# Two weight chunks loaded before the last expert rows, three more buffers in the row ring, and the order of two small steps

## The chip, the cores and the metric

The kernel runs on one core of one Trainium2 chip. The metric is the device time of one execution in microseconds (us). Of the kernel before there are three timed runs and one profiled run.

## The reference, cut to what matters

Two networks run one after the other on 256 tokens of width 1024, in float32. The change touches the second one only, in its two latent layers:

```python
for l in range(DEPTH):                       # DEPTH = 2
    ...
    hx = modulate(x, sh1, s1)                # rms(x) * (1 + s1) + sh1
    q, k, v, u = split_cols(hx @ w_in[l])    # w_in[l]: 1024 x 1792
    ...                                      # attention, conformer convolution
    x = x + g1 * merge_groups(o_attn, o_conv, beta_attn[l], beta_conv[l], w_o[l])
    x = x + g2 * peer(modulate(x, sh2, s2), peer_wq[l], peer_keys[l], peer_u[l], peer_v[l])

def peer(h, w_pq, sub_keys, u_tab, v_tab):
    ...                                      # 8 heads x 16 experts of 16384 for each token
    u = jnp.take(u_tab, ec, axis=0)
    act = jax.nn.gelu(jnp.einsum('cd,ced->ce', hc, u), approximate=False)
    v = jnp.take(v_tab, ec, axis=0)
    return jnp.einsum('ce,ced->cd', (act * wc).astype(h.dtype), v)
```

So each token fetches 128 expert pairs (a row of `u` and the row of `v` beside it, 8 KB together) in each layer.

## The kernel before, in words

**Tiling.** The 256 tokens are two tiles (t = 0, 1) of 128 partitions. In a latent layer the picks of both tiles are served one after the other: step n = 0 to 255 is pick n of tile 0 up to 127, and of tile 1 from 128 on. Below such a step is a *row*. One row is one indirect DMA of 128 x 2048 float32 words (1.05 MB), issued by GpSimd (POOL) from line 2895 of the kernel before. VectorE (DVE) takes the dot product of its `u` half with the tokens (line 2841). ScalarE (ACT) makes the coefficient and a scaled identity (lines 2782 to 2789). TensorE (PE) adds the `v` half into PSUM with four matmuls (line 2705), and counts the row as used in `scaled_rows_used`.

**The ring.** Rows land in buffers that other stages have left. `SLOT_FROM_TO` gives each buffer the steps in which it takes part, and `ring_plan` hands each row the buffer that was longest unused. POOL issues row n when the row that had the buffer before (`follows`) is used. Before the change that is row n - 13 from step 80 on and row n - 10 from step 186 on. A buffer's first row waits for what `free` says of it. `W` is the weight buffer of four slots. The ring holds both halves of slots 0, 2 and 3, and both halves of slot 1, of which the second is no part of any weight chunk.

**The seam.** The projection `hx @ w_in` of the next latent layer uses four chunks in `W`: chunk 0 (512 columns, 2.10 MB), chunk 1 (256 columns, 1.05 MB), chunks 2 and 3 (512 each). SyncE (SP) loads them in `latent_sp` with `first_load`, behind a wait that row 255 has landed (`pair_in(sp, l, 255)`) and behind each chunk's own wait for the last use of its slot. PE projects in the order (chunk 0, tile 0), (chunk 1, tile 0), (chunk 0, tile 1), (chunk 1, tile 1), and then the convolution inputs from chunks 2 and 3 for both tiles at once. Ahead of the i-th of these, `TURNS2` may put the *turn* of a tile: PE transposes the normalised tile (line 588), and ACT writes it with scale and shift into `XT` (line 958, eight activations). Tile 0's turn of layer 1 stands within the last rows of layer 0. Tile 1's norm needs the finished sums: DVE adds them onto `X` (lines 2829, 2830), sums the squares (1241), ACT takes the root (949, in `stream_act_head`), and DVE scales (1257). ACT also copies each projection out of PSUM (line 983).

**Layer 0.** The same code, `stream_pe_in` and `stream_act_in`, runs at the start of latent layer 0, where tile 1's norm comes from the end of the first network.

**Queues.** Each engine works through its own instructions in order. The row DMAs are all in POOL's queue, the weights in SP's.

Of the kernel before, what the change touches and what calls it, by code (L numbers as in the profile page):

```python
# [28 lines left out]
D = 1024  # L29
S = 256  # L30
TT = S // P
DK = D // P
# [13 lines left out]
QH, KVH = 8, 2  # L46
QW, KVW = QH * HD, KVH * HD
# [5 lines left out]
EH, EK, TOPK = 8, 128, 16  # L53
PICKS = EH * TOPK
# [6 lines left out]


(SLOT_ROWS, SLOT_G, SLOT_PROJ, SLOT_KV, SLOT_QKT, SLOT_PROBS, SLOT_W0B, SLOT_W1B, SLOT_W0A, SLOT_W1A,
 SLOT_W2A, SLOT_W2B, SLOT_W3A, SLOT_W3B) = range(14)
SLOT_FROM_TO = [(0, 72), (0, 180), (0, 256), (0, 180), (0, 256), (0, 180), (0, 256), (0, 256), (24, 256), (24, 256),
                (76, 256), (76, 256), (76, 256), (76, 256)]
SLOTS_OF_CHUNK = [(SLOT_W0A, SLOT_W0B), (SLOT_W1A,), (SLOT_W2A, SLOT_W2B), (SLOT_W3A, SLOT_W3B)]


Fetch = namedtuple("Fetch", ["slot", "turn", "follows"])  # L70
# [131 lines left out]
def program(nc, A, out):  # L202
    with ExitStack() as ctx:
# [183 lines left out]
        def pair_slot(n):  # L387
            slot = ROW_AT[n].slot
            if slot < SLOT_W0B:
                return B["EARLY"][slot]  # L390
            i, half = {SLOT_W0B: (0, 1), SLOT_W1B: (1, 1), SLOT_W0A: (0, 0), SLOT_W1A: (1, 0),
                       SLOT_W2A: (2, 0), SLOT_W2B: (2, 1), SLOT_W3A: (3, 0), SLOT_W3B: (3, 1)}[slot]
            return W[:, i, half * 2 * D:(half + 1) * 2 * D]
# [116 lines left out]
        def stream_buffers(ph, latent):  # L510
            B = {}
            B["KTC"] = KV[:, 0:L * KVH * S].rearrange("p (l h s) -> p l h s", l=L, h=KVH)
            B["VC"] = KV[:, L * KVH * S:KV_WORDS].rearrange("p (l t n) -> p l t n", l=L, t=TT)
            B["QR"] = sbuf("QR", [P, TT, QW + 2 * KVW], at=ph)
            B["T1"] = PROD[:, 0:TT * 320].rearrange("p (t n) -> p t n", t=TT)
            B["QKT"] = sbuf("QKT", [P, 2 * D], at=ph)
            B["QT"] = B["QKT"][:, 0:D].rearrange("p (k s) -> p k s", k=QH // 2)
            B["KT"] = B["QKT"][:, D:2 * D].rearrange("p (h s) -> p h s", h=KVH)
            B["V"] = sbuf("V", [P, 2 * TT, KVW], at=ph)
            if latent:  # L520
                B["SCALE"] = sbuf("SCALE", [P, NSCALE, P], at=ph)
# [24 lines left out]
            B["KEYS"] = B["PROJ2"][:, 0:1024]
            if latent:
                B["EARLY"] = [AR[:, 2 * D:4 * D], G[:, 0:2 * D], B["PROJ2"][:, 0:2 * D], KV[:, 0:2 * D],
                              B["QKT"][:], AR[:, 4 * D:6 * D]]
            B["TI"] = sbuf("TI", [P, 2 * EH, TOPK], U32, at=ph)  # L550
            B["TF"] = sbuf("TF", [P, 2 * EH, TOPK], at=ph)
            B["BV"] = sbuf("BV", [P, EH, TOPK], at=ph)
            B["BJ"] = sbuf("BJ", [P, EH, TOPK], U32, at=ph)
            B["J"] = sbuf("J", [P, 2, PICKS], U32, at=ph)
            B["JF"] = sbuf("JF", [P, 2, PICKS], at=ph)
            B["EI"] = sbuf("EI", [P, 2 + TT, PICKS], at=ph)
            return B
# [32 lines left out]
                groups.at["xT", t, j, "bank"] = b  # L590

        PROJ2_ORDER = [(c, t) for t in range(TT) for c in range(2)]
        TURNS2 = {0: 0, 1: 1}

        def stream_pe_in(pe, s, banks, groups, B, beside=None, first=0, turned=0):

# [370 lines left out]
        def bank_for(act, s, groups):  # L967

            def bank(*name):
                act.wait_ge(s.groups_done, groups.of(*name))  # L970
                return groups.at[name + ("bank",)]

            return bank

        def stream_act_in(act, s, groups, B, nk, beside=None, left=False, turned=0, rooted=0):
            bank = bank_for(act, s, groups)

            for i, (c, t) in enumerate(PROJ2_ORDER):
                o, n = ((0, 512), (512, 256))[c]
# [1562 lines left out]
        KS = AR[:, 2 * D:4 * D].rearrange("p (t d) -> p t d", t=TT)  # L2542
        KGATE = AR[:, 4 * D:5 * D]
        KVS = AR[:, 5 * D:5 * D + TT * 2 * KVW].rearrange("p (t n) -> p t n", t=TT)
        KD = AR[:, 6 * D:6 * D + TT * 2 * KVW].rearrange("p (t h c d) -> p t h c d", t=TT, h=KVH, c=2)
        KW = CT

        def keys_pe_cols(pe, s, banks, groups, B):
# [105 lines left out]
        with ExitStack() as ph:  # L2654
# [55 lines left out]
            def latent_sp(sp):  # L2710
                for l in range(L):
# [15 lines left out]
                    if l + 1 < L:  # L2727
                        sp.wait_ge(s.rot_ready, 2)
                        small_load(sp, l + 1, 0)
                        pair_in(sp, l, TT * PICKS - 1)  # L2730
                        for c in range(WS):
                            sp.wait_ge(s.scaled_rows_used, max(LAST_USE[i] for i in SLOTS_OF_CHUNK[c]) + 1)
                            first_load(sp, c, L + l + 1)
                sp.dma_start(FG[:], A["final_g_2"].rearrange("(o n) -> o n", o=1).to_broadcast([P, D])).then_inc(final_loaded, 16)
# [135 lines left out]
            def latent_pool(pool):  # L2870
                for l in range(L):
# [6 lines left out]
                            SLOT_W0B: [(s.groups_done, groups.of("product", "Y", 1, 0))], SLOT_W1B: [(s.groups_done, groups.of("product", "Y", 1, 1))],  # L2878
                            SLOT_W0A: [(s.groups_done, groups.of("product", "O", 1, 0))], SLOT_W1A: [(s.groups_done, groups.of("product", "O", 1, 1))],
                            **{i: [(s.groups_done, groups.of("pq", 1, 1))] for i in (SLOT_W2A, SLOT_W2B)},  # L2880
                            **{i: [(s.groups_done, groups.of("pq", 1, 3))] for i in (SLOT_W3A, SLOT_W3B)}}

                    for n in range(TT * PICKS):
                        t, m = divmod(n, PICKS)
# [134 lines left out]
```

## Time and profile before

| | us |
|---|---|
| median of 3 runs | 2949.33 |
| lowest, highest | 2945.37, 2960.22 |
| the profiled execution, own time | 2948.2 |
| its span | 2946.0 |
| PE busy | 2458.4 (83%) |
| DVE busy | 2102.6 (71%) |
| POOL busy | 1121.5 (38%) |
| ACT busy | 818.3 (28%) |

The span is what the profiler saw between the first and the last instruction. All times in the rows below count from the span's start. In the profile's slices the DMA engines move some 420 GB/s through the two stretches of expert rows of the latent layers, which are about 1450 to 2112 us and 2280 to 2915 us. Between the two lies the seam.

### The profile page before, as it was taken

How to read it: one execution, taken by the hardware profiler on the slowest of the kernel's cores; microseconds unless marked ns; L12 is line 12 of the kernel's file. 1: busy time of each engine (PE TensorE's matmuls, PEld its weight loads, DVE VectorE, ACT ScalarE, POOL GpSimd, SP SyncE). 2: the span in 40 equal slices, each digit the busy share in tenths (PEclk: the TensorE clock that was granted, in tenths of full speed). 3: DMA queues.
4: the chain of work that ended last, by engine and by line, in shares of the span. 5: the costliest groups of instructions: out<-in, count | busy, mean ns of one | idle time of the engine just before them, and what ended most of it. 6: DMA issues, size and time to landing. Idle time of an engine off the chain costs nothing.

```text
span 2946.0 us, 27822 instructions
## 1 busy us (share of the span) xinstructions
PE 2458.4 (83%) x8610; PEld 1392.9 (47%) x8610; DVE 2102.6 (71%) x4478; ACT 818.3 (28%) x2274; POOL 1121.5 (38%) x1121
## 2 busy tenths in 40 slices
PE   6996897988888899989789877869798888877776
PEld 3664364755536476656445423324375444333322
DVE  1659479888775978888687777765456877777654
ACT  1231111000001100012454434334323444433443
POOL 1100344766552576643133433334120333333332
PEclk9988887999988799989899999989998999999999
DMA  8359999999997999983399999999930999999997
GB/s 337 149 185 347 375 414 357 385 411 413 406 387 275 362 383 410 406 327 139 133 400 420 420 420 421 420 419 400 384 122 17 401 420 420 420 420 420 420 420 319
DMA packets 183478, 1038.89 MB, mean 353 GB/s; under 512 B 26971, under 2 KB 28978, under 8 KB 99876
## 3 DMA queue, kind: packets, MB, share of 16 engines
q0 software_dynamic: 147456, 805.37, 67.6%
q1 hardware_dynamic: 35292, 230.38, 19.8%
q8 instruction: 70, 1.15, 0.2%
q10 hardware_dynamic: 584, 1.36, 0.1%
q14 instruction: 76, 0.62, 0.1%
HBM read 1032.60 MB, written 4.44 MB: 352 GB/s over the span
## 4 chain that ended last, share of the span: by engine, by line
DMA 34%; PE 31%; DVE 21%; issue 6%; POOL 4%; ACT 3%; SPq 0%; ACTq 0%; DVEq 0%; POOLq 0%
DMA W<-in_peer_uv,IDX 15%; PE PS L340 13%; PE PS L2705 12%; DMA ROWS<-in_peer_uv,IDX 5%; DVE ROWS L1351 3%; DMA ROWS<-in_peer_uv,COEF 3%; DMA QKT<-in_peer_uv,IDX 3%; DMA PROJ<-in_peer_uv,IDX 3%; POOL ROWS L2534 3%; DVE ROWS L2326 3%; DMA ROWS<-in_peer_uv,IDXV 2%; PE PS L2137 1%; PE PS L478 1%; DMA G<-in_peer_uv,IDX 1%; DVE PROD L2339 1%
## 5 line engine op out<-in xcount | busy, mean ns | idle before, releaser
L2705 PE MATMUL PS<-W,SCALE 128*128 128x512 f32 x1216 | 569.6, 610 | 83.0 <-ACT SCALE L2789 81.2
L2841 DVE CUSTOM_DVE_ANT_0 W<-W,PS 128x1024 f32<-128x1024 f32 x304 | 368.3, 1220 | 270.2 <-DMA W<-in_peer_uv,IDX 267.8
L2895 POOL DMA_INDIRECT W<-in_peer_uv,IDX x304 | 290.4, 955 | 421.0 <-PE PS L2705 367.1
L2705 PEld LDWEIGHTS PS<-W,SCALE 128*128 128x128 f32 x1216 | 223.1, 193 | 409.6 <-issue 408.6
L2534 POOL DMA_INDIRECT ROWS<-in_peer_uv,IDX x206 | 221.2, 1074 | 402.6 <-DVE IDX L1648 150.6
L2127 PE MATMUL PS<-XT,W 128*128 128x256 f32 x1408 | 307.3, 379 | 0.0
L2127 PEld LDWEIGHTS PS<-XT,W 128*128 128x128 f32 x1408 | 267.8, 190 | 45.5 <-issue 10.1
L2782 ACT ACTIVATE DOT<-DOT 128x1 f32<-128x1 f32 x512 | 103.4, 202 | 611.6 <-DVE DOT L2841 591.8
L340 PE MATMUL PS<-W,XT 128*128 128x512 f32 (+2 forms) x576 | 230.9, 559 | 25.0 <-issue 17.8
L340 PE MATMUL PS<-XT,W 128*128 128x128 f32 (+1 forms) x1344 | 218.5, 323 | 3.7 <-ACT XT L1071 3.7
L2789 ACT ACTIVATE SCALE<-C,COEF 128x128 f32<-128x128 f32 x512 | 205.6, 402 | 48.0 <-PE PS L2705 1.0
L340 PEld LDWEIGHTS PS<-XT,W 128*128 128x128 f32 x1344 | 200.9, 194 | 26.8 <-issue 6.7
L2326 DVE CUSTOM_DVE_ANT_0 ROWS<-ROWS,PS 128x1024 f32<-128x1024 f32 x154 | 182.3, 1218 | 39.7 <-DMA ROWS<-in_peer_uv,IDX 32.9
L340 PEld LDWEIGHTS PS<-W,XT 128*128 128x128 f32 x576 | 111.6, 204 | 142.2 <-issue 130.3
L2705 PE MATMUL PS<-G,SCALE 128*128 128x512 f32 x128 | 92.9, 867 | 94.2 <-ACT SCALE L2789 90.4
L2785 ACT ACTIVATE COEF<-DOT,WGT 128x1 f32<-128x1 f32 x512 | 150.8, 295 | 48.3 <-DVE WGT L1660 0.6
L2339 DVE SCALAR_TENSOR_TENSOR PROD<-ROWS,COEF,PROD 128x1024 f32<-128x1024 f32 x102 | 131.0, 1284 | 31.0 <-DMA ROWS<-in_peer_uv,COEF 20.3
L340 PE MATMUL PS<-W,CT 128*128 128x512 f32 x320 | 147.1, 617 | 6.9 <-ACT CT L1122 4.1
L2534 POOL DMA_INDIRECT ROWS<-in_peer_uv,COEF x102 | 114.9, 1126 | 55.1 <-DVE PROD L2339 29.2
L2895 POOL DMA_INDIRECT ROWS<-in_peer_uv,IDX x48 | 45.4, 945 | 237.4 <-DVE EI L1650 179.0
L2705 PE MATMUL PS<-PROJ,SCALE 128*128 128x512 f32 x192 | 107.4, 687 | 28.7 <-ACT SCALE L2789 28.7
L2339 DVE SCALAR_TENSOR_TENSOR H<-ROWS,COEF,H 128x1024 f32<-128x1024 f32 x81 | 104.0, 1284 | 23.6 <-DMA ROWS<-in_peer_uv,IDXV 16.9
(411 smaller groups left out, 3838.8 us busy)
## 6 DMA issues: line engine op xcount, KB each, us to landing
W<-in_w_up SPq DMA_DIRECT2D x44, 1024.0 KB
W<-in_w_in SPq DMA_DIRECT2D x21, 2048.0 KB, 11.1
W<-in_w_mod SPq DMA_DIRECT2D x7, 4096.0 KB, 12.7
W<-in_w_down SPq DMA_DIRECT2D x22, 1024.0 KB
W<-in_peer_wq SPq DMA_DIRECT2D x6, 2048.0 KB, 9.2
W<-in_w_o SPq DMA_DIRECT2D x6, 2048.0 KB, 9.8
W<-in_w_out SPq DMA_DIRECT2D x4, 2048.0 KB, 10.3
ROWS<-in_w_mod SPq DMA_DIRECT2D x5, 1024.0 KB, 11.7
```

Of the source, the lines that this page charges most:

```text
L340: ins = nc.tensor.matmul(PS[:, b, cols[0]:cols[1]], lhs(k), rhs(k), start=start and k == 0, stop=stop and k == n_k - 1)
L1351: ins = nc.vector.scalar_tensor_tensor(B["U"][:, j, :], B["PAD"][:, j, k:k + S], tap, B["U"][:, j, :], ALU.mult, ALU.add)
L2127: ins = nc.tensor.matmul(PS[:, 2 * r + half, j * S:(j + 1) * S], up_half(i, half)[:, k, j * P:(j + 1) * P], XT[:, k, :], start=(k == 0), s ...
L2326: nc.vector.tensor_tensor_reduce(beside_slot(l, m), beside_slot(l, m), h, 1.0, 0.0, ALU.mult, ALU.add, DOT[:, 0, m:m + 1]).then_inc(beside ...
L2339: nc.vector.scalar_tensor_tensor(total, slot, coef, total, ALU.mult, ALU.add).then_inc(beside_used, 1)
L2534: nc.gpsimd.indirect_dma_start(beside_slot(l, n), None, one_by_one, bass.IndirectOffsetOnAxis(index[:, n % PICKS:n % PICKS + 1], 0),).then ...
L2705: ins = nc.tensor.matmul(PS[:, SUMS2[t] + h, :], SCALE[:, n % NSCALE, :], v_of(n)[:, h * 512:(h + 1) * 512], start=m == 0, stop=m == PICKS ...
L2782: nc.scalar.activation(DOT[:, t, one], DOT[:, t, one], ACT.Gelu).then_inc(s.gelu_ready, 1)
L2785: nc.scalar.activation(COEF[:, t, one], DOT[:, t, one], ACT.Copy, scale=WGT[:, t, one]).then_inc(s.coef_ready, 1)
L2789: nc.scalar.activation(SCALE[:, n % NSCALE, :], ident, ACT.Copy, scale=COEF[:, t, one]).then_inc(s.scale_ready, 1)
L2841: nc.vector.tensor_tensor_reduce(u_of(n), u_of(n), h_of(t), 1.0, 0.0, ALU.mult, ALU.add, DOT[:, t, m:m + 1]).then_inc(s.rows_used, 1)
L2895: nc.gpsimd.indirect_dma_start(pair_slot(n), None, in_pairs, bass.IndirectOffsetOnAxis(IDX[:, t, m:m + 1], 0),).then_inc(pair_signal(fetch ...
```

## The change

It has five parts, listed here by what they do:

1. `W0A`, `W0B`, `W1A` and the buffer `PROJ` leave the ring at step 236. Chunks 0 and 1 are issued by SP as soon as the last rows in their slots are used (row 228 for slot 0, row 229 for slot 1), ahead of the wait for row 255. Chunks 2 and 3 stay behind it.
2. Three parts of the `ROWS` buffer join the ring: `QPT` from step 100, `SC0` and `SC1` from step 232. Each waits for the work that used it last.
3. The planner then gives other distances: row n - 14 from step 101 on, n - 11 from step 191 to 231, and n - 9 from step 239 on (before: 13, 10, 10).
4. `KD`, a small buffer of the key step in layer 0, moves to a place that is not in the ring.
5. In both latent layers tile 1's turn stands ahead of the third projection and no longer ahead of the second, and ACT's root for tile 1 stands ahead of its first copy.

```diff
-SLOT_FROM_TO = [(0, 72), (0, 180), (0, 256), (0, 180), (0, 256), (0, 180), (0, 256), (0, 256), (24, 256), (24, 256),
-                (76, 256), (76, 256), (76, 256), (76, 256)]
+SLOT_FROM_TO = [(0, 72), (0, 180), (0, 236), (0, 180), (0, 256), (0, 180), (0, 236), (0, 256), (24, 236), (24, 236),
+                (76, 256), (76, 256), (76, 256), (76, 256), (100, 256), (232, 256), (232, 256)]
+EARLY_CHUNKS = 2
...
+                B["LATE"] = [AR[:, 6 * D:8 * D], AR[:, 0:2 * D], AR[:, 2 * D:4 * D]]
...
-        TURNS2 = {0: 0, 1: 1}
+        TURNS2 = {0: 0, 2: 1}
...
             bank = bank_for(act, s, groups)
+            if rooted < turned:
+                root(act, s, 1, 1, 1.0 / D, 1)
+                rooted = TT
...
-        KD = AR[:, 6 * D:6 * D + TT * 2 * KVW].rearrange("p (t h c d) -> p t h c d", t=TT, h=KVH, c=2)
+        KD = AR[:, 5 * D + TT * 2 * KVW:6 * D].rearrange("p (t h c d) -> p t h c d", t=TT, h=KVH, c=2)
...
                         small_load(sp, l + 1, 0)
-                        pair_in(sp, l, TT * PICKS - 1)
                         for c in range(WS):
+                            if c == EARLY_CHUNKS:
+                                pair_in(sp, l, TT * PICKS - 1)
                             sp.wait_ge(s.scaled_rows_used, max(LAST_USE[i] for i in SLOTS_OF_CHUNK[c]) + 1)
                             first_load(sp, c, L + l + 1)
...
+                            SLOT_QPT: [(s.groups_done, groups.of("ps", 1, 3, 1))],
+                            **{i: [(s.picks_ready, TT * EH)] + ([(s.groups_done, groups.of("kxT", DK // 2 - 1))] if l == 0 else [])
+                               for i in (SLOT_SC0, SLOT_SC1)}}
```

On SP, at the seam of the two latent layers, the four chunk loads stand so before (`W<-in_w_in`; 128x4096 is a chunk of 512 columns, 128x2048 the one of 256; `row_landed0` is the signal of row 255):

```order
L380 DMA G<-in_ln_g 128x512
L380 DMA G<-in_ln_b 128x512
L361 DMA W<-in_w_in 128x4096 [waits scaled_rows_used_0,row_landed0]
L361 DMA W<-in_w_in 128x2048 [waits scaled_rows_used_0]
L361 DMA W<-in_w_in 128x4096 [waits scaled_rows_used_0] x2
```

and so after:

```order
L381 DMA G<-in_ln_g 128x512
L381 DMA G<-in_ln_b 128x512
L362 DMA W<-in_w_in 128x4096 [waits scaled_rows_used_0]
L362 DMA W<-in_w_in 128x2048 [waits scaled_rows_used_0]
L362 DMA W<-in_w_in 128x4096 [waits scaled_rows_used_0,row_landed0]
L362 DMA W<-in_w_in 128x4096 [waits scaled_rows_used_0]
```

The order of SP's DMAs is the same. The wait for row 255 has moved from the first chunk to the third.

On PE, behind the last row of layer 0, there stood before (`W,XT` of 512 columns is chunk 0, of 256 columns chunk 1; `C,CT` are the transposes of tile 1):

```order
L2705 MATMUL PS<-QKT,SCALE 128x512
L340 MATMUL PS<-W,XT 128x512 [waits sums_added_0,first_loaded0,xT_ready_1]
L340 MATMUL PS<-W,XT 128x512 x7
L588 MATMUL PS<-C,CT 128x128 [waits cols_ready_1,norm_ready_1]
L588 MATMUL PS<-C,CT 128x128 x3
L588 MATMUL PS<-C,CT 128x128 [waits xT_ready_1]
L588 MATMUL PS<-C,CT 128x128 x3
L340 MATMUL PS<-W,XT 128x256 [waits xT_ready_1,first_loaded1]
L340 MATMUL PS<-W,XT 128x256 x7
L340 MATMUL PS<-W,XT 128x512 [waits sums_added_0,xT_ready_1]
```

and there stand after:

```order
L2712 MATMUL PS<-W,SCALE 128x512
L341 MATMUL PS<-W,XT 128x512 [waits sums_added_0,first_loaded0,xT_ready_1]
L341 MATMUL PS<-W,XT 128x512 x7
L341 MATMUL PS<-W,XT 128x256 [waits cols_ready_1,first_loaded1]
L341 MATMUL PS<-W,XT 128x256 x7
L592 MATMUL PS<-C,CT 128x128 [waits xT_ready_1,norm_ready_1]
L592 MATMUL PS<-C,CT 128x128 x3
L592 MATMUL PS<-C,CT 128x128 [waits xT_ready_1]
L592 MATMUL PS<-C,CT 128x128 x3
L341 MATMUL PS<-W,XT 128x512 [waits sums_added_0,xT_ready_1]
```

The projection with chunk 1 for tile 0 has moved from behind the transposes of tile 1 to ahead of them. The projection behind the transposes is now one that reads tile 1's own `XT`.

On ACT, behind the last row's activations, there stood before (`rt<-st` is the root, `XT<-PS` the turn):

```order
L983 COPY PROJ_2<-PS 128x512 [waits groups_done_1]
L949 ACT_TABLE_LOAD
L949 ACTIVATE rt<-st,eps 128x1 [waits stat_ready_1]
L958 ACTIVATE XT<-PS,MODC 128x128 [waits groups_done_1,cols_ready_1]
L958 ACTIVATE XT<-PS,MODC 128x128 x3
```

and there stand after:

```order
L953 ACT_TABLE_LOAD
L953 ACTIVATE rt<-st,eps 128x1 [waits stat_ready_1]
L990 COPY PROJ_2<-PS 128x512 [waits groups_done_1]
L990 COPY PROJ_2<-PS 128x256 [waits groups_done_1]
L962 ACTIVATE XT<-PS,MODC 128x128 [waits groups_done_1,cols_ready_1]
```

The root and its table load have moved ahead of the first copy.

## Rows read from the trace of the kernel before

**Rows 1.** Windows: start:end, length, busy of five engines, PEclk, DMA share, GB/s.
```profile
1510.00:2030.00 520.00, 421.44 (x1099) 191.54 (x1098) 379.86 (x938) 210.36 (x651) 193.49 (x202) 0.93 1.01 420
2030.00:2040.00 10.00, 10.00 (x25) 4.36 (x24) 6.30 (x15) 8.55 (x26) 5.16 (x6) 1.00 0.83 300
2040.00:2104.00 64.00, 53.20 (x127) 21.64 (x126) 34.02 (x61) 30.73 (x90) 22.70 (x24) 0.97 1.01 418
...
2340.00:2920.00 580.00, 472.57 (x1177) 203.47 (x1175) 408.16 (x987) 236.50 (x735) 218.28 (x231) 0.94 1.01 420
```

**Rows 2.** Timeline of POOL: start, duration, engine, line, operation, [idle before, releaser].
```profile
2020.54 0.93 POOL L2895 DMA_INDIRECT W<-in_peer_uv,IDX  x1 [0.75 <-PE PS L2705]
2030.93 0.94 POOL L2895 DMA_INDIRECT W<-in_peer_uv,IDX  x1 [9.47 <-PE PS L2705]
...
2091.55 0.94 POOL L2895 DMA_INDIRECT QKT<-in_peer_uv,IDX  x1 [1.03 <-PE PS L2705]
```

**Rows 3.** Timeline of SP at the end of layer 0's rows.
```profile
2055.32 0.43 SPq L380 DMA_DIRECT2D G<-in_ln_b  x1
2112.36 2.07 SPq L361 DMA_DIRECT2D W<-in_w_in  x4
```

**Rows 4.** Timeline of PE at the seam.
```profile
2114.85 1.95 PE L2705 MATMUL PS<-QKT,SCALE 128*128 128x512 f32 x4 [0.51 <-ACT SCALE L2789]
2120.14 8.52 PE L340 MATMUL PS<-W,XT 128*128 128x512 f32 x16 [3.34 <-issue]
2131.93 1.09 PE L588 MATMUL PS<-C,CT 128*128 128x128 f32 x8 [3.27 <-DVE CT L1257]
```

**Rows 5.** Timeline of DVE at the seam.
```profile
2112.36 1.22 DVE L2841 CUSTOM_DVE_ANT_0 QKT<-QKT,PS 128x1024 f32<-128x1024 f32 x1 [1.24 <-DMA QKT<-in_peer_uv,IDX]
...
2119.51 1.22 DVE L1241 CUSTOM_DVE_ANT_0 PROD<-X 128x1024 f32<-128x1024 f32 x1
...
2131.12 0.75 DVE L1257 TENSOR_SCALAR CT<-X,ri 128x1024 f32<-128x1024 f32 x1
```

**Rows 6.** Timeline of ACT at the seam.
```profile
2128.70 0.58 ACT L983 COPY PROJ<-PS 128x512 f32<-128x512 f32 x1 [13.99 <-PE PS L340]
...
2132.69 2.90 ACT L958 ACTIVATE XT<-PS,MODC 128x128 f32<-128x128 f32 x8 [1.80 <-PE PS L588]
2138.21 0.37 ACT L983 COPY PROJ<-PS 128x256 f32<-128x256 f32 x1 [2.62 <-PE PS L340]
2145.07 0.58 ACT L983 COPY PROJ<-PS 128x512 f32<-128x512 f32 x1 [6.50 <-PE PS L340]
```

**Rows 7.** Windows within the seam, columns as in rows 1.
```profile
2120.10:2124.00 3.90, 3.86 (x6) 1.83 (x7) 0.63 (x2) 0.00 (x0) 0.00 (x0) 0.63 1.07 456
...
2133.00:2136.40 3.40, 3.40 (x11) 2.64 (x10) 0.00 (x0) 2.59 (x8) 3.20 (x6) 0.54 0.77 314
...
2138.20:2145.00 6.80, 6.80 (x17) 2.98 (x16) 0.00 (x0) 0.37 (x1) 4.29 (x8) 1.00 0.00 0
```

**Rows 8.** Timeline of PE, two rows of layer 0 behind a pause.
```profile
1476.02 1.96 PE L2705 MATMUL PS<-ROWS,SCALE 128*128 128x512 f32 x4 [2.37 <-ACT SCALE L2789]
...
1959.14 3.65 PE L2705 MATMUL PS<-PROJ,SCALE 128*128 128x512 f32 x4 [2.70 <-ACT SCALE L2789]
```

**Rows 9.** Timeline of PE at the start of layer 0.
```profile
1304.32 1.97 PE L588 MATMUL PS<-C,CT 128*128 128x128 f32 x8 [6.45 <-DVE CT L1257]
...
1348.05 1.47 PE L334 MATMUL PS<-C,QR 128*128 128x128 f32 x12
```

**Rows 10.** Timeline of ACT at the start of layer 0.
```profile
1297.91 0.58 ACT L983 COPY PROJ<-PS 128x512 f32<-128x512 f32 x1 [4.04 <-PE PS L340]
...
1305.53 2.90 ACT L958 ACTIVATE XT<-PS,MODC 128x128 f32<-128x128 f32 x8 [5.78 <-PE PS L588]
1310.30 0.37 ACT L983 COPY PROJ<-PS 128x256 f32<-128x256 f32 x1 [1.87 <-PE PS L340]
```

**Rows 11.** Timeline of DVE at the start of layer 0.
```profile
1345.17 0.29 DVE L1336 COPY V<-KV 128x256 f32<-128x256 f32 x1
```

More of the change, by code:

```diff
@@ L63 @@
 (SLOT_ROWS, SLOT_G, SLOT_PROJ, SLOT_KV, SLOT_QKT, SLOT_PROBS, SLOT_W0B, SLOT_W1B, SLOT_W0A, SLOT_W1A,
- SLOT_W2A, SLOT_W2B, SLOT_W3A, SLOT_W3B) = range(14)
-SLOT_FROM_TO = [(0, 72), (0, 180), (0, 256), (0, 180), (0, 256), (0, 180), (0, 256), (0, 256), (24, 256), (24, 256),
-                (76, 256), (76, 256), (76, 256), (76, 256)]
+ SLOT_W2A, SLOT_W2B, SLOT_W3A, SLOT_W3B, SLOT_QPT, SLOT_SC0, SLOT_SC1) = range(17)
+SLOT_FROM_TO = [(0, 72), (0, 180), (0, 236), (0, 180), (0, 256), (0, 180), (0, 236), (0, 256), (24, 236), (24, 236),
+                (76, 256), (76, 256), (76, 256), (76, 256), (100, 256), (232, 256), (232, 256)]
 SLOTS_OF_CHUNK = [(SLOT_W0A, SLOT_W0B), (SLOT_W1A,), (SLOT_W2A, SLOT_W2B), (SLOT_W3A, SLOT_W3B)]
+EARLY_CHUNKS = 2
 Fetch = namedtuple("Fetch", ["slot", "turn", "follows"])
@@ L390, in pair_slot @@
                 return B["EARLY"][slot]
+            if slot >= SLOT_QPT:
+                return B["LATE"][slot - SLOT_QPT]
             i, half = {SLOT_W0B: (0, 1), SLOT_W1B: (1, 1), SLOT_W0A: (0, 0), SLOT_W1A: (1, 0),
@@ L2880, in latent_pool @@
                             **{i: [(s.groups_done, groups.of("pq", 1, 1))] for i in (SLOT_W2A, SLOT_W2B)},
-                            **{i: [(s.groups_done, groups.of("pq", 1, 3))] for i in (SLOT_W3A, SLOT_W3B)}}
+                            **{i: [(s.groups_done, groups.of("pq", 1, 3))] for i in (SLOT_W3A, SLOT_W3B)},
+                            SLOT_QPT: [(s.groups_done, groups.of("ps", 1, 3, 1))],
+                            **{i: [(s.picks_ready, TT * EH)] + ([(s.groups_done, groups.of("kxT", DK // 2 - 1))] if l == 0 else [])
+                               for i in (SLOT_SC0, SLOT_SC1)}}
                     for n in range(TT * PICKS):
```

## The prediction

> **What bounds the kernel now.** I read the GB/s and share columns of the windows first, since the change moves loads. In layer 0's rows the DMA engines are full: share 1.01 at 420 GB/s over 520 us, 418 in the last 64 us before the ring runs out, and 420 again over 580 us of layer 1's rows [rows 1]. The reader is to see one hole, 2030 to 2040, at 300 GB/s. A row is 1.05 MB, so at 420 GB/s it costs 2.5 us, and 256 of them set the length of each row stretch. PE, DVE and ACT only follow. POOL's timeline explains the hole: it issued one row at 2020.54, waited 9.47 us for PE and issued the next at 2030.93 [rows 2]. From there to the last issue at 2091.55 I count 29 issues, so the one at 2030.93 is row 227, and in the old ring row 227 follows row 217.
>
> Then the timelines of the seam. The last row is taken by DVE at 2112.36 and by PE until 2114.85 + 1.95 = 2116.80 [rows 4, 5]. SP issues all four chunks at 2112.36, though its last small load was out at 2055.32 + 0.43 = 2055.75 [rows 3]. PE waits 3.34 us for chunk 0 until 2120.14. (The row calls the releaser "issue". PE's waits there are XT, old sums and chunk 0, and only chunk 0 was still on its way.) It projects for 8.52 us, waits another 3.27 us for DVE's norm of tile 1, and turns tile 1 at 2131.93 [rows 4]. The norm ran at 2131.12, though its sum of squares was done by 2119.51 + 1.22 = 2120.73 [rows 5]: ACT's root stood behind the copy at 2128.70 [rows 6]. From there PE is the bound: ACT's copies end a projection each, at 2138.21 (chunk 1, tile 0) and 2145.07 (chunk 0, tile 1) [rows 6].
>
> Last the clock. Behind each of the two waits TensorE is granted 0.63 and 0.54 of full speed, which is a mix of 1.2 and 2.4 GHz, and 1.00 in 2138 to 2145 [rows 7]. At 1.00 a 512-column projection takes 2145.07 - 2138.21 = 6.86 us, and behind the wait it took 8.52: 1.7 us lost. A pause of 2.70 us costs as much elsewhere (four matmuls in 3.65 us), while one of 2.37 us cost nothing (1.96 us) [rows 8].
>
> **The change, part by part.** *Early chunks.* They remove the 3.34 us wait, and with it the low clock behind it. But they add 2.10 + 1.05 = 3.15 MB to a transfer system that has no room before row 255: 3.15 MB / 420 GB/s = 7.5 us, by which row 255 lands later. Before, these bytes moved after the row stretch, when nothing else needed the DMA engines. That is the heart of the sum. Bounds: at least 0 (if chunks and rows did not compete), at most 7.5. I take 7.5, since every row of the stretch shows a full share. SP can issue chunk 0 once row 228 is used, and it is free at 2055.75, some 56 us before the old end, so both chunks are in place in time. Chunks 2 and 3 are needed only behind four projections (over 20 us) and stay covered.
>
> The Trainium skill has a rule on this ("DMA: Bandwidth & Descriptors", section "Issuing engines are not separate DMA queues"): transfers started by different engines end up on the same 16 DMA engines and interleave. It speaks against this change. By it the early chunks cost their 7.5 us. By the opposite they would be free and the first rival below would hold. The trace shows SP's chunks at about the same rate, 456 GB/s, that POOL's rows have, which agrees with one shared ceiling [rows 1, 7].
>
> *Deeper ring.* In the new plan row 227 follows row 216, the row whose use had released row 226 before, so it is issued at about 2021.5 and not 2030.93. The hole is (420 - 300) / 420 x 10 = 2.9 us wide; one more row in flight fills 2.5 of it. Bounds 0 and 2.9; I take 2.5. In all other windows there is no hole, so depth 14 for 13 earns nothing. Depth 9 for 10 at the end: the last row was issued at 2091.55 and taken at 2112.36, 20.8 us or eight rows of queue, so one row less in the queue still leaves the engines full. Cost 0; if that cover failed, a row of 2.5 us. The first row of `QPT` waits for the last key scores at step 89 while 12 rows are queued: nothing. `KD` moves at no cost: same instruction, other address.
>
> So row 255 comes 7.5 - 2.5 = 5.0 us later than now.
>
> *Turn and root.* After the change PE does (chunk 0, tile 0), (chunk 1, tile 0), turn, (chunk 0, tile 1). With the root first, the norm of tile 1 is ready about 5 us behind the last row, under the first projection, so the 3.27 us wait goes. But a new one comes: the projection behind the turn reads `XT` of tile 1, and ACT writes that until 2132.69 + 2.90 = 2135.59, which is 3.66 us after the turn began at 2131.93, 2.6 us after PE's transposes ended [rows 4, 6]. Before, (chunk 1, tile 0) lay over it. PE then has 1.1 us of work in 3.7 us, longer than the pause of 2.70 that lowered the clock [rows 8], so I charge the next projection 1.7 us (bounds 0 and 1.7).
>
> Seam from the last row's end to the end of (chunk 0, tile 1), now: 2145.07 - 2116.80 = 28.3 us. After: 6.86 + 3.43 (half, for 256 columns) + 3.66 + 6.86 + 1.7 = 22.5 us. Saved 5.8, with the first projection at full clock because PE comes to it straight from the row. If it ran low again, 1.7 less.
>
> *Start of layer 0.* The first projection ends at 1297.91, and tile 1's norm comes late whatever ACT does: PE waits 6.45 us for it until 1304.32 [rows 9, 10]. After, (chunk 1, tile 0) fills part of that wait. The turn stays at 1304.32, and the next projection starts when `XT` is there, 1305.53 + 2.90 = 1308.43, instead of 1310.30 [rows 10]: 1.9 us. The low clock of 1.7 us, now spent in the short projection and the turn, would fall into the long one: net 0.2 (bounds 0 and 1.9). PE leads DVE there by enough for this to pass on: DVE is done at 1345.46, PE turns q and k at 1348.05 [rows 9, 11].
>
> **Sum.** +5.0 - 5.8 - 0.2 = -1.0 us. The profiled execution took 2948.2 (span 2946.0 and 2.2 around it), so 2947.2; the median of the runs shown is 1.1 above it: **2948.3**. Layer 1's rows are full at 420 GB/s throughout [rows 1], so a shift in the seam passes to the end undiminished, and nothing there shrinks.
>
> **The rivals.**
> - *The early bytes are free.* Then the last row moves by -2.5 and not +5.0: 7.5 us better, 2940.8. For it: the share column is an average over 16 engines and could hide some room. Against: 420 GB/s is never passed by rows. Chance 0.10.
> - *The clock stays high in both new pauses.* 3.4 us better, 2944.9. For it: the pause of 2.37 without loss [rows 8]. Against: 2.70 with it, and little work around ours. Chance 0.15.
> - *Slower: the ring gives nothing back.* The place is the DMA queue between 2021 and 2040. If the earlier row 227 finds its bytes already covered, or the hole reopens elsewhere (PE is busy all 10 us of 2030 to 2040 and could again hold the ring), the whole 7.5 us stands against 5.8 + 0.2: +1.5, 2950.8, and with the first projection at low clock too 2952.5. It decides once less than 1.5 us of the hole is recovered. Chance 0.20.
> - *The change doesn't do what it says:* SP's chunks stay late, because another wait ahead of them holds. Then only turn and root act, under a wait for chunk 0 that stays: 2948 to 2949. Against: SP stood free from 2055.75 [rows 3]. Chance 0.05.
>
> **How the numbers follow.** The forecast has 0.50. Its neighbours reach from 2940.8 to 2952.5. Runs of the kernel before spread from 2945 to 2960, so I add 2 us above: 2941 to 2955. What a measurement of this kernel can tell from no change is about 0.5%, 14.7 us. No case comes near that on either side. For what I don't see I give 0.04 to each side, and 0.92 to no difference.
>
> **What would show it.** In the profile after: SP issues two chunk loads near 2056 and two more near 2117; POOL's 9.5 us wait before 2031 comes one row later and the hole at 2030 to 2040 shrinks to under 1 us; DVE takes row 255 near 2117.4; PE goes from the last row to the first projection within 0.5 us; that projection takes about 6.9 us; behind the transposes stands a wait for `XT` on ACT of about 2.6 us and then a granted clock near 0.5. Wrong would be: row 255 at 2110 (the bytes were free) or beyond 2120 (no recovery), a pause in layer 1's rows with ring distance 9, or a move of the span by over 8 us.

## The result, and the profile after

Over 42 runs of each the kernel after the change has a median of 2955.48 us (2948.08 to 2961.15), the kernel before 2947.88 us (2936.12 to 2960.22). The ratio is 1.0028 with a 95% interval of 1.0021 to 1.0035, which is +8.3 us (6.2 to 10.3). That is less than the 0.5% which the prediction calls a difference, but the median lies just outside the predicted range of 2941 to 2955 us, and the difference has the wrong sign: -1.0 us was forecast. The profiled execution took 2956.31 us (span 2954.1), 8.1 us more than that of before.

Read first the DMA share in the windows of the kernel after (columns as in [rows 1]):

```profile
1510.00:2030.00 520.00, 423.31 (x1092) 189.92 (x1092) 382.60 (x942) 212.66 (x658) 199.07 (x207) 0.92 1.01 420
2030.00:2040.00 10.00, 8.46 (x33) 5.85 (x32) 4.92 (x8) 4.25 (x15) 0.91 (x1) 1.00 0.99 412
2040.00:2050.00 10.00, 10.00 (x25) 4.43 (x24) 6.24 (x14) 8.82 (x23) 6.45 (x8) 1.00 0.97 371
...
2120.00:2128.00 8.00, 6.32 (x14) 2.03 (x12) 3.69 (x6) 3.15 (x11) 0.00 (x0) 1.00 0.25 105
2340.00:2920.00 580.00, 476.41 (x1182) 205.76 (x1180) 410.52 (x992) 238.29 (x740) 220.90 (x233) 0.93 1.01 420
```

The row stretches run at 420 GB/s as before. The hole of [rows 1] is about half as large: (420 - 412) and (420 - 371) over 10 us are together 1.4 us at full rate, against 2.9. (The window 2120 to 2128, with 105 GB/s, is the end of the stretch and is taken up further down.) POOL's timeline shows the row that the deeper ring issues ahead of the long wait, at 2028.70:

```profile
2028.70 0.94 POOL L2906 DMA_INDIRECT ROWS<-in_peer_uv,IDX  x1 [0.78 <-PE PS L2712]
2039.10 0.94 POOL L2906 DMA_INDIRECT W<-in_peer_uv,IDX  x1 [9.46 <-PE PS L2712]
```

At the seam, SP (one merged row for all four chunks: the two early ones are issued at 2063.94 and 2064.41, the other two at 2128.14 and 2128.51), then PE, DVE and ACT:

```profile
2063.94 65.00 SPq L362 DMA_DIRECT2D W<-in_w_in  x4
```

```profile
2130.64 1.95 PE L2712 MATMUL PS<-W,SCALE 128*128 128x512 f32 x4 [0.53 <-ACT SCALE L2797]
2132.43 10.48 PE L341 MATMUL PS<-W,XT 128*128 128x512 f32 x32
2142.75 1.04 PE L592 MATMUL PS<-C,CT 128*128 128x128 f32 x8
2146.41 10.59 PE L341 MATMUL PS<-W,XT 128*128 128x512 f32 x32 [2.62 <-ACT XT L962]
```

```profile
2128.14 1.22 DVE L2849 CUSTOM_DVE_ANT_0 W<-W,PS 128x1024 f32<-128x1024 f32 x1 [1.26 <-DMA W<-in_peer_uv,IDX]
...
2137.07 0.75 DVE L1264 TENSOR_SCALAR CT<-X,ri 128x1024 f32<-128x1024 f32 x1
```

```profile
2139.49 0.59 ACT L990 COPY PROJ<-PS 128x512 f32<-128x512 f32 x1 [2.65 <-PE PS L341]
...
2143.45 2.91 ACT L962 ACTIVATE XT<-PS,MODC 128x128 f32<-128x128 f32 x8
2153.58 0.59 ACT L990 COPY PROJ<-PS 128x512 f32<-128x512 f32 x1 [7.22 <-PE PS L341]
```

Both waits of PE in [rows 4] are gone, and the one for `XT` that the prediction named stands in their place. The end of (chunk 0, tile 1) has moved from 2145.07 [rows 6] to 2153.58, +8.5 us. But at the first turn of layer 0, ahead of every instruction that the prediction speaks of, the kernel after is already 5.6 us late:

```profile
1309.92 1.97 PE L592 MATMUL PS<-C,CT 128*128 128x128 f32 x8 [3.42 <-DVE CT L1264]
```

In [rows 9] that turn starts at 1304.32. So part of the loss has to be looked for earlier. Between the turn and the first row of layer 0 another 3.5 us are lost (DVE takes that row at 1462.20, against 1453.12 before); then the rows are 6.7 us longer and the seam 7.3 us shorter, and from ACT's copy of (chunk 0, tile 1) to the end both kernels take the same within 0.4 us. The first difference is at 50 to 70 us, in the context's projections. ACT there before:

```profile
51.79 0.58 ACT L983 COPY PROJ<-PS 128x512 f32<-128x512 f32 x1 [10.23 <-PE PS L340]
52.27 2.91 ACT L958 ACTIVATE XT<-PS,MODC 128x128 f32<-128x128 f32 x8
55.25 0.37 ACT L983 COPY PROJ<-PS 128x256 f32<-128x256 f32 x1
62.41 0.58 ACT L983 COPY PROJ<-PS 128x512 f32<-128x512 f32 x1 [6.79 <-PE PS L340]
```

and after:

```profile
50.29 0.59 ACT L990 COPY PROJ<-PS 128x512 f32<-128x512 f32 x1 [9.63 <-PE PS L341]
53.74 0.37 ACT L990 COPY PROJ<-PS 128x256 f32<-128x256 f32 x1 [2.87 <-PE PS L341]
54.01 2.91 ACT L962 ACTIVATE XT<-PS,MODC 128x128 f32<-128x128 f32 x8
66.95 0.59 ACT L990 COPY PROJ<-PS 128x512 f32<-128x512 f32 x1 [10.03 <-PE PS L341]
```

`stream_act_in` is also called by the context, with `turned=0`, and reads the same table `TURNS2`. So the change moves ACT's turn of tile 1 behind the copy of (chunk 1, tile 0) there as well, while PE's order stays, since it is called with `turned=TT`. In the kernel after PE then waits for `XT` a second time, at 57 us (the last two rows; the first is the kernel before, where PE runs through all 64 matmuls behind one wait):

```profile
41.62 24.20 PE L340 MATMUL PS<-W,XT 128*128 128x512 f32 x64 [3.47 <-ACT XT L958]
40.71 13.00 PE L341 MATMUL PS<-W,XT 128*128 128x512 f32 x32 [3.48 <-ACT XT L962]
56.98 13.39 PE L341 MATMUL PS<-W,XT 128*128 128x512 f32 x32 [3.27 <-ACT XT L962]
```

(chunk 0, tile 1) takes 66.95 - 56.98 = 10.0 us behind that wait, against about 7 at full clock. The window 57 to 71 has a granted clock of 0.80 (second row), against 1.00 in the kernel before (first row):

```profile
57.00:71.00 14.00, 14.00 (x54) 10.04 (x53) 2.98 (x2) 1.34 (x3) 0.00 (x0) 1.00 0.41 152
57.00:71.00 14.00, 14.00 (x36) 7.96 (x37) 0.12 (x1) 0.96 (x2) 0.00 (x0) 0.80 0.08 33
```

### The profile page after: what moved, and what is told of

Same layout as the page of the kernel before. It is cut to its first block, busy times and chain, and to the rows that moved or that the text cites. A ratio compares the mean times of both kernels' runs of the same rounds, so it can differ in the third digit from the quotient of the medians.

```text
span 2954.1 us, 27824 instructions
## 1 busy us (share of the span) xinstructions
PE 2466.3 (83%) x8610; PEld 1398.6 (47%) x8610; DVE 2102.9 (71%) x4478; ACT 818.9 (28%) x2274; POOL 1124.3 (38%) x1121
## 4 chain that ended last, share of the span: by engine, by line
DMA 33%; PE 31%; DVE 21%; issue 8%; POOL 4%; ACT 4%; SPq 0%; ACTq 0%; DVEq 0%; POOLq 0%
PE PS L341 13%; DMA W<-in_peer_uv,IDX 11%; PE PS L2712 11%; DMA ROWS<-in_peer_uv,IDX 6%; DMA QKT<-in_peer_uv,IDX 6%; DVE ROWS L1358 3%; DMA ROWS<-in_peer_uv,COEF 3%; POOL ROWS L2541 3%; DVE ROWS L2333 2%; DMA ROWS<-in_peer_uv,IDXV 2%; PE PS L2134 1%; PE PS L2144 1%; PE PS L481 1%; DMA G<-in_peer_uv,IDX 1%; DVE H L2346 1%
## 5 line engine op out<-in xcount | busy, mean ns | idle before, releaser
L2712 PE MATMUL PS<-W,SCALE 128*128 128x512 f32 x1112 | 551.6, 639 | 138.8 <-ACT SCALE L2797 138.5
L2849 DVE CUSTOM_DVE_ANT_0 W<-W,PS 128x1024 f32<-128x1024 f32 x278 | 335.3, 1220 | 218.3 <-DMA W<-in_peer_uv,IDX 211.5
L2906 POOL DMA_INDIRECT W<-in_peer_uv,IDX x278 | 267.0, 961 | 479.2 <-PE PS L2712 424.6
L2712 PEld LDWEIGHTS PS<-W,SCALE 128*128 128x128 f32 x1112 | 215.5, 203 | 455.6 <-issue 454.6
L2541 POOL DMA_INDIRECT ROWS<-in_peer_uv,IDX x206 | 220.8, 1072 | 408.8 <-DVE IDX L1655 149.0
L2333 DVE CUSTOM_DVE_ANT_0 ROWS<-ROWS,PS 128x1024 f32<-128x1024 f32 x154 | 182.1, 1218 | 41.7 <-DMA ROWS<-in_peer_uv,IDX 35.7
L2712 PE MATMUL PS<-ROWS,SCALE 128*128 128x512 f32 x336 | 169.0, 628 | 42.1 <-ACT SCALE L2797 34.5
L2906 POOL DMA_INDIRECT ROWS<-in_peer_uv,IDX x84 | 80.2, 955 | 288.9 <-DVE EI L1657 181.5
L2849 DVE CUSTOM_DVE_ANT_0 ROWS<-ROWS,PS 128x1024 f32<-128x1024 f32 x84 | 102.5, 1220 | 74.9 <-DMA ROWS<-in_peer_uv,IDX 74.4
L2712 PEld LDWEIGHTS PS<-ROWS,SCALE 128*128 128x128 f32 x336 | 62.5, 195 | 135.2 <-issue 135.0
## 6 DMA issues: line engine op xcount, KB each, us to landing
W<-in_w_out SPq DMA_DIRECT2D x4, 2048.0 KB, 10.3
```

The source lines that it names most:

```text
L2333: nc.vector.tensor_tensor_reduce(beside_slot(l, m), beside_slot(l, m), h, 1.0, 0.0, ALU.mult, ALU.add, DOT[:, 0, m:m + 1]).then_inc(beside ...
L2541: nc.gpsimd.indirect_dma_start(beside_slot(l, n), None, one_by_one, bass.IndirectOffsetOnAxis(index[:, n % PICKS:n % PICKS + 1], 0),).then ...
L2712: ins = nc.tensor.matmul(PS[:, SUMS2[t] + h, :], SCALE[:, n % NSCALE, :], v_of(n)[:, h * 512:(h + 1) * 512], start=m == 0, stop=m == PICKS ...
L2849: nc.vector.tensor_tensor_reduce(u_of(n), u_of(n), h_of(t), 1.0, 0.0, ALU.mult, ALU.add, DOT[:, t, m:m + 1]).then_inc(s.rows_used, 1)
L2906: nc.gpsimd.indirect_dma_start(pair_slot(n), None, in_pairs, bass.IndirectOffsetOnAxis(IDX[:, t, m:m + 1], 0),).then_inc(pair_signal(fetch ...
```

## The experiments

Each kernel was timed in five rounds beside the kernel before. The us in the headings are the ratio minus one times the median of before, with the 95% interval. "Change, context kept", "change, seam only", "context's turn alone" and the first "early root at the seam" were timed on another chip than the rest, each beside the kernel before on the same chip. From each profile I took four lengths: the context's (chunk 0, tile 1) copy on ACT; DVE's first row of layer 0 to row 255; row 255 to ACT's copy of (chunk 0, tile 1) at the seam; and the span.

| kernel | context copy at | row 0 to row 255 | row 255 to copy | span |
|---|---|---|---|---|
| before | 62.41 | 659.24 | 32.71 | 2946.0 |
| renumbered semaphores | 62.70 | 657.99 | 31.32 | 2936.0 |
| context's turn alone | 68.55 | 658.95 | 29.59 | 2950.9 |
| turn and root alone | 67.60 | 658.86 | 32.90 | 2953.6 |
| change, late chunks | 67.40 | 658.69 | 32.66 | 2955.0 |
| the change | 66.95 | 665.94 | 25.44 | 2954.1 |
| loads alone | 63.12 | 666.99 | 26.04 | 2956.9 |
| change, context kept | 61.81 | 667.31 | 27.13 | 2948.6 |
| change, seam only | 61.88 | 665.99 | 27.12 | 2948.2 |
| early root at the seam | 60.69 | 660.01 | 28.71 | 2941.8 |
| the same again | 61.51 | 658.70 | 28.99 | 2941.5 |
| turn and root at the seam | 62.23 | 659.04 | 30.94 | 2940.4 |
| root, chunk 0 early | 61.70 | 663.62 | 22.55 | 2940.8 |
| root, chunks 0, 1 early | 61.97 | 667.05 | 22.55 | 2944.4 |

The column of spans shows why one profile is not enough: "before" and "renumbered semaphores" have the same instructions and differ by 10 us, 6.7 of it ahead of layer 0. In the ten profiles whose context is as before, the turn at the start of layer 0 lies anywhere between 1297.62 and 1314.73 us; the latest is "loads alone", whose profile is 10.9 us longer than that of before while its timings are not. So the 5.6 us between the two profiles above prove nothing by themselves, and what the context costs is read from the timings. The three lengths are steadier. What comes behind them is steady too: from the copy to the end it is 797.5 to 801.4 us in all fourteen, so what happens at the seam passes to the end, within that scatter, as the prediction assumed.

**Renumbered semaphores: 0.0 us (-3.8 to +4.1).**

```diff
-        pair_landed = [sem(f"pair_landed{i}") for i in range(FRESH)]
+        pair_landed = [sem(f"pair_landed{i}") for i in range(FRESH + 3)]
```

> The kernel before with three more semaphores that nothing uses, declared where the change declares its three, so that every later semaphore has the number that it has after the change; no instruction is added or moved. In the two profiles the kernel after was already 5.6 us late at 1283 us, ahead of its first changed instruction. Theory 1 (those 5.6 us are the scatter of one execution against another): the same as before within 2 us, and the turn at the start of layer 0 between 1303 and 1311 us by chance. Rival (the numbering of the semaphores costs time in the first 1283 us): 4 to 6 us slower than before, turn near 1310 in the profile.

The numbering costs nothing that can be seen. The turn came at 1297.65, earlier than the 1303 to 1311 expected, so chance alone moves it by more than the 5.6 us in question. Scatter was no full answer either, as the next kernel shows.

**Turn and root alone: +9.1 us (5.6 to 13.0).** Kernel before, with the `TURNS2` line and the early root of the change.

> The kernel before with the moved turn and the early root alone; ring and chunk loads as before. Theory 1: start of layer 0 +0.7 us (as the profile after showed), at the seam PE still waits about 3.3 us for chunk 0, then 8.5 + 3.4 + 3.7 + 7 to 8 us, so the end of (chunk 0, tile 1) about 1 to 2 us earlier than before; in all -1 to 0 us. Rival (the turn's new place, with its wait for XT in both layers, is what costs): 3 us or more slower than before.

The rival is right in its number and wrong in its place (the edit moves the context's turn as well). The seam is as long as before (32.90), and the context copy is 5 us late, as after the change.

**Loads alone: +0.9 us (-3.2 to +5.0).** Kernel after, with `TURNS2` and root as before.

> The changed kernel with turn and root where they were; early chunks and deeper ring kept. Theory 1 (the early bytes cost 7.5 us at the last row and the ring gives back only 1.5, and the longer tail of the last rows adds about 1.5): last row 6 to 8 us later, at the seam 3.3 us of waiting and 1.7 us of low clock saved, root wait kept: +2 to +4 us. Rival (the loads cost little, the turn costs): within 1 us of before.

The interval holds the rival (within 1 us) and theory 1 (+2 to +4 us) alike. The lengths refute the rival's reason: the rows are 8 us longer than 658.97, the mean of the seven profiles with the old ring and late chunks, and the seam gives 6.7 back against the kernel before.

**Change with late chunks: +4.7 us (1.2 to 8.3).**

```diff
-EARLY_CHUNKS = 2
+EARLY_CHUNKS = 0
```

> The changed kernel with all four chunks issued behind row 255 again (EARLY_CHUNKS 0); deeper ring, turn and root as changed. Theory 1 (the bytes cost, the ring gives 1.5 us): last row 1.5 us earlier than before, DMA tail as before, chunk wait of 3.3 us at the seam back: -3 to -1 us against before, 8 to 11 us better than the changed kernel. Rival (the ring plan itself, its other rows or the semaphores of the new slots, costs the time): slower than before by 4 us or more although no byte goes early.

I had expected it faster than before, since I still charged the early loss to scatter. It contains the context's turn. What it settles is the ring. Row 0 to row 255 is 658.69 us, against the 658.97 of the old ring: the new ring gives 0.3 us, less than the scatter of those seven (657.99 to 660.01).

**Change with the context kept: +2.1 us (-1.8 to +6.2).** In `stream_act_in`:

```diff
+            turns = {0: 0, 1: 1} if rooted else TURNS2
...
-                if i in TURNS2 and TURNS2[i] >= turned:
+                if i in turns and turns[i] >= turned:
...
```

> The changed kernel, but in the context's input projections ScalarE turns tile 1 ahead of the copy of (chunk 1, tile 0) as before (the change's table of turns is read by the context as well). Theory 1 (the change moves that turn too; TensorE then waits 3.3 us for XT and runs low behind it, +4.5 us at 62 us, and this passes to the end): (chunk 0, tile 1) of the context near 62.5 instead of 67, total 4 to 5.5 us less than the changed kernel, so +2.5 to +4 us on before. Rival (hidden later, as the search of the context has slack): as the changed kernel, +7.5 us.

**Change at the seam only: +1.2 us (-2.4 to +5.0).** The same with the old order in layer 0 too, and the root early only at the seam.

> The changed kernel, with the moved turn and the early root at the seam between the layers alone; context and layer 0 as before; early chunks and deeper ring kept. Theory 1 (context +4.7, start of layer 0 +1.0 and 2.2 us of low clock behind it, near 1411; early bytes +7.5 to 8, seam -7): 0 to +1 us on before, 7 to 8 less than the changed kernel. Rival (the early bytes are what makes the kernel slower): +4 us or more.

With the context's turn back in its place the excess over before falls from 8.3 us to 2.1 (and to 1.2 with layer 0's turn back too); each has an interval of some 4 us to either side. Layer 0's turn makes no difference that can be seen. Low clock near 1411, which I had put on layer 0's turn, is in this kernel as well, where that turn has not moved (first row; the second is the kernel before):

```profile
1402.03 8.91 PE L341 MATMUL PS<-W,CT 128*128 128x512 f32 x16 [1.23 <-ACT CT L1131]
```

```profile
1403.85 7.13 PE L340 MATMUL PS<-W,CT 128*128 128x512 f32 x16 [1.23 <-ACT CT L1122]
```

That part of the expectation was wrong.

**Context's turn alone: +5.6 us (1.8 to 9.7).** Kernel before, in `stream_act_in`:

```diff
+            turns = {0: 0, 2: 1} if rooted else TURNS2
...
```

> The kernel before, with the context's turn of tile 1 on ScalarE moved behind the copy of (chunk 1, tile 0); nothing else. Theory 1: +4.5 to +5 us on before. Rival (hidden later): within 1.5 us.

This shows it directly: eight activations and a copy change places on one engine at 52 us, and the whole program is 5.6 us longer, with an interval that leaves out zero. Only the size is loose. A second pair says the same: turn and root moved everywhere cost 9.1 us, and moved at the seam alone -0.3 (below), the context and layer 0 being the difference.

**Early root at the seam alone: -4.4 us (-8.6 to -0.6), and again -6.8 us (-11.2 to -2.7).** Kernel before, in `stream_act_in`:

```diff
             bank = bank_for(act, s, groups)
+            if rooted < turned and not left:
+                root(act, s, 1, 1, 1.0 / D, 1)
+                rooted = TT
```

> The kernel before, with the root of tile 1 ahead of the first copy at the seam alone; turn, ring and loads as before. Theory 1 (the norm's late root costs 3.27 us at the seam and most of 1.7 us of low clock behind it, and nothing in its place): end of (chunk 0, tile 1) 3 to 5 us earlier, total -3 to -4.5 us, faster than both kernels. Rival (the first projection, still behind the wait for chunk 0, then runs longer at low clock, as in the two kernels with late chunks and an early root, 9.9 us instead of 8.5): -1.5 us or less.

> The kernel before with the early root at the seam alone, a second time, beside the others of this call. Theory 1: -3 to -4.5 us on before again, seam 28 to 29 us. Rival (the first result, 0.9985 with an interval that reached 0.9998, was chance): within 1.5 us of before.

Faster than both kernels, twice. PE at its seam:

```profile
2124.32 8.72 PE L340 MATMUL PS<-W,XT 128*128 128x512 f32 x16 [4.31 <-issue]
2132.88 1.04 PE L588 MATMUL PS<-C,CT 128*128 128x128 f32 x8
2133.75 13.94 PE L340 MATMUL PS<-W,XT 128*128 128x256 f32 x48
```

The wait for the norm, 3.27 us in [rows 4], is gone. The 48 matmuls behind run at full clock here (13.94 us, as they do with the renumbered semaphores alone). The wait for chunk 0 stays. By the lengths the gain is 2.4 us (28.85 against a mean of 31.2 with the old seam), a little under both timings; the intervals hold it in the first case and miss it by 0.3 us in the second, so the size is open between 2.4 and 7 us, and the sign is not.

**Turn and root at the seam: -0.3 us (-4.1 to +3.5).**

> The kernel before with the moved turn and the early root, both at the seam alone; ring, loads, context and layer 0 as before. Theory 1 (the turn's new place makes TensorE wait 2.6 us for XT, while (chunk 1, tile 0) no longer covers it): row 255 to the end of (chunk 0, tile 1) 32 to 33 us, as in the kernel with turn and root moved everywhere, against 28.7 with the early root alone; total 3 to 4.5 us more than the early root alone, within 1.5 us of before. Rival (the turn's place is neutral at the seam): as the early root alone, -3 to -4 us.

The total is as expected, and the length of 30.94 is a little under the 32 to 33 expected. The turn's new place gives back what the root had won:

```profile
2127.76 1.04 PE L588 MATMUL PS<-C,CT 128*128 128x128 f32 x8
2131.41 12.28 PE L340 MATMUL PS<-W,XT 128*128 128x512 f32 x32 [2.61 <-ACT XT L959]
```

**Root early, chunk 0 early: -3.2 us (-6.8 to +0.6); both chunks early: -2.9 us (-6.5 to +0.6).** Kernel after, `TURNS2` as before, root early only at the seam, `EARLY_CHUNKS` 1 or 2.

> The changed kernel with the turn where it was everywhere, the root early at the seam alone, and only chunk 0 early (2.1 MB, 5.0 us at 420 GB/s). Theory 1 (every early byte costs its time at row 255, the deeper ring gives nothing, the seam saves the wait for chunk 0 and for the norm): first row to last row about 664 us instead of 659; row 255 to the end of (chunk 0, tile 1) 22.5 to 24 us instead of 28.7 in the kernel with the early root alone; total within 1.5 us of that kernel, -3 to -5 us on before. Rival (the tail of the last rows grows with anything early): row 255 at 666 or later, total no better than before.

> As the kernel with one early chunk, but with both early (3.15 MB, 7.5 us). Theory 1: row 255 7.5 us after the kernels without early bytes (first to last row 666.5), seam as with one early chunk, since chunk 1 is needed only a projection later; total 2.5 us more than with one early chunk, -2 to +1 us on before. Rival (chunk 1 must be early too): seam 2 us or more shorter than with one.

The lengths came as theory 1 had them. 2.10 MB early: rows 4.7 us longer than 658.97. 3.15 MB early: 8.1 us longer. The seam is 22.55 in both, so chunk 1's early bytes buy nothing. Early loads and late loads end level: against the early root alone, one chunk costs 4.7 us and saves 6.3 (28.85 - 22.55), and two cost 8.1 for the same 6.3. The timings do not separate these kernels from each other.

## Why the prediction was wrong

*The part that was left out.* The step that failed first is the coverage of "the change, part by part" (the list of the change, too, names the two latent layers only). It prices the turn at the seam and at the start of layer 0, and the sum +5.0 - 5.8 - 0.2 has no term for the context, which uses the same table; it put that at nothing without a reason. There PE had no wait ahead of (chunk 0, tile 1) and now has 3.27 us and low clock behind it. Measured: +5.6 us (1.8 to 9.7), from the kernel with this alone; and by the context copy, a mean of 67.6 us in the four profiles that move it (66.95 to 68.55) against 62.0 in the ten that don't (60.69 to 63.12). That the two figures agree to a tenth is chance. The delay does not simply pass through: at a DVE reciprocal near 185 us (184.97 before, 187.92 after) the four are only 4.2 us behind the ten in the mean, and at the turn at the start of layer 0 they are 8.0 us behind, amid a scatter of 17 us. That it costs time at the end is shown by the timings; the way it gets there is not.

*Early chunks, +7.5.* Right. Rows are 7.7 us longer with them and the new ring together (mean of the five kernels with 3.15 MB early, 666.66, against 658.97). No kernel has early chunks in the old ring; that nearly all of the 7.7 is theirs follows from the new ring's 0.3 us without them. 2.10 MB cost 4.7 us where 420 GB/s gives 5.0. The Trainium skill's rule ("DMA: Bandwidth & Descriptors", section "Issuing engines are not separate DMA queues") is borne out by that: chunks that SP started took their time from rows that POOL started.

*Deeper ring, -2.5.* Wrong, and the second step that failed: -0.3. The extra row was issued early, as forecast, and the hole shrank, but no row had been late because of the hole. DVE's rows on both sides of it, in the kernel before:

```profile
2029.79 1.22 DVE L2841 CUSTOM_DVE_ANT_0 W<-W,PS 128x1024 f32<-128x1024 f32 x1 [1.26 <-DMA W<-in_peer_uv,IDX]
2034.58 1.21 DVE L2841 CUSTOM_DVE_ANT_0 PROJ<-PROJ,PS 128x1024 f32<-128x1024 f32 x1
2035.71 1.22 DVE L2841 CUSTOM_DVE_ANT_0 QKT<-QKT,PS 128x1024 f32<-128x1024 f32 x1
2037.22 1.22 DVE L2841 CUSTOM_DVE_ANT_0 W<-W,PS 128x1024 f32<-128x1024 f32 x1 [0.28 <-DMA W<-in_peer_uv,IDX]
2039.73 1.22 DVE L2841 CUSTOM_DVE_ANT_0 W<-W,PS 128x1024 f32<-128x1024 f32 x1 [1.28 <-DMA W<-in_peer_uv,IDX]
```

Four rows in 9.94 us, 2.49 each, the same pace as outside (DVE was held by other work at 2031 to 2034.6 and made it up by 2037.2); and over the same work in the kernel after 2047.95 - 2037.94 = 10.01. The step read a loss of bytes per us as a loss of rows. Two more profiles show it more strongly. They are of kernels with the same ring and the same early bytes, "change, context kept" and "root, chunks 0, 1 early", and the windows are the 50 us that hold the hole and the 8 us just before row 255:

```profile
2013.00:2063.00 50.00, 47.98 (x123) 23.45 (x122) 26.08 (x50) 23.57 (x70) 19.13 (x21) 0.97 0.96 385
2112.00:2120.00 8.00, 6.63 (x14) 2.03 (x12) 3.69 (x6) 3.07 (x11) 0.00 (x0) 1.00 0.51 210
```

```profile
2013.00:2063.00 50.00, 46.01 (x122) 22.14 (x121) 26.97 (x50) 24.11 (x70) 18.93 (x21) 1.00 1.01 414
2112.00:2120.00 8.00, 6.58 (x14) 2.03 (x12) 3.69 (x6) 3.12 (x11) 0.00 (x0) 1.00 0.23 96
```

The hole is (420 - 385) / 420 x 50 = 4.2 us in the first, more than before the change (394 GB/s, 3.1 us), and 0.7 us in the second. Yet row 0 to row 255 takes 667.31 and 667.05 us. A hole 3.5 us smaller bought 0.3 us. Where the regained bytes went shows at the end of the stretch. Here are the DMA busy shares in tenths, 40 slots of 0.4 us each, of the kernel with turn and root alone (old ring) from 2108 on, where DVE takes row 255 at 2120.82:

```profile
DMA  9999999899999999999993222212000000981969
```

and of the change with late chunks (new ring) from 2108 on, where DVE takes row 255 at 2121.52:

```profile
DMA  9999999989999996552211101011000000009202
```

The full rate ends at about 2116.4 and 2114.4. Then a few of the 16 engines work on for 4.4 us in the one and 7.1 in the other until row 255 is there. With the new ring most engines finish 2.7 us sooner relative to the last row, and the last row does not come sooner. So the pace seems to be set by the engines that lag. The records as I read them do not tell the 16 engines apart, so which they are, and that they never idle in the hole, is an inference. The Trainium skill has both halves of it ("DMA: Bandwidth & Descriptors"): by its section "Why a DMA increments its semaphore by 16 and not by 1", a transfer that GpSimd issues counts as landed when all 16 engines have reported, and by "Latency and other measured facts" two of the 16 are usually slower in such transfers. The tail agrees; no run here names the two. This is the slower rival, "the ring gives nothing back", at the place it gave. By bytes it stood on its own mark (1.5 us of the hole recovered), by time past it (0.3 us). Its +1.5 us is what the prediction's own terms sum to without the ring; most of the rest up to +8.3 is the context's turn.

*Seam, -5.8.* The mechanism held, and the size varies. Row 255 to copy is 29.59 to 32.71 in the three kernels with the old seam (mean 31.2), and 25.44 to 27.13 in the three with the new seam and early chunks (mean 26.6): -4.6 us. The XT wait of 2.6 us was exact. The low clock behind it was there in two of those three (12.3 us for 32 matmuls) and absent in the profile after (10.59), where the seam was therefore shorter than forecast: 2153.58 - 2132.59 = 21.0 instead of 22.5. So the charge of 1.7 us for low clock came out in some profiles and not in others. Of the seam's parts it is the root that wins and the turn that loses: without early chunks the length is 28.7 and 29.0 with the root alone and 30.9 to 32.9 with the turn as well; with both chunks early it is 22.55 against 25.4 to 27.1.

*Start of layer 0, -0.2.* Nothing to be seen, in either direction. From the turn to row 0 the two profiles differ by 3.5 us, but not by the change: it is 148.8 to 149.1 us in three profiles (before, renumbered semaphores, loads alone) and 151.9 to 153.5 in the other eleven, and seven of these have layer 0's turn where it was. Those three are the ones in which the projection at about 1404 us ran at full clock, which accounts for about 2 us. Why the clock fell there in eleven is open.

*Sum.* +5.6 + 7.7 - 4.6 = +8.7 us, against +8.3 (6.2 to 10.3) measured. The agreement is closer than the terms are known: the first alone has 4 us to either side.

*The signs it gave.* Those at the seam came: two chunk loads 64 us ahead of row 255, PE straight from the last row into the first projection, the wait for `XT` of 2.6 us. The low clock behind it did not, in this profile. Of those for the ring, the early row came, and the hole shrank to 1.4 us instead of under 1. Row 255 came at 2128.14, beyond the 2120 named as "no recovery"; 9.1 us of that are there at row 0 already, and without them it is 2119.1, so that sign is not clear of the scatter. The one for the whole, a move of the span by over 8 us, came too (8.1), and was rightly named as what would make the prediction wrong.

## What to carry to other kernels

A table or helper that sets an order is read wherever it is called: list all callers, and compare each engine's order from the first instruction to the last, not only at the place the change is meant for. Then hold the two profiles against each other in time from the start. An offset that exists before the place under study may be noise (here it was 6.7 us between two profiles of the same instructions) or a finding; a kernel with that part alone, timed many times, tells which.

Where rows of equal size are fed through a ring, judge a hole in the transfer rate by the times at which rows are taken on either side of it. Where they keep their pace, as here, filling the hole gives nothing. And split a change: here one moved root was worth 2.4 to 7 us, and what was bundled with it cost more.

## What was not expected of the hardware

- The last 1.05 MB row ends in a tail in which the DMA share is 0.3 and falls towards nothing. It lasts 4.4 us with the old ring and 7.1 with the new one in the two profiles above, though the new ring has one row less in flight there (9 instead of 10).
- With the same ring and the same bytes the hole near 2035 us costs 0.7 us in one profile and 4.2 in another, and the rows take the same time.
- The same instructions behind the same wait run at either clock. The projection at about 1404 us ran at full clock (0.45 us a matmul) in three of the fourteen profiles and took 8.88 to 9.42 us instead of 7.13 in the other eleven, with the same 1.23 us wait ahead of it; both orders of layer 0 are among the slow ones.
- Two profiles of the same instructions differ by 6.7 us before layer 0 begins, while the row stretch of 659 us repeats within 1.3 us in the same two, and within 2.0 in the seven with the old ring.
